# Five late weight and input items in memory of their own, and two output transfers on another queue

**Profiler page.** One profiled execution on the slowest core, in us unless ns is written; L12 is line 12 of the kernel. 1 busy time (PEld: TensorE's weight loads), 2 busy tenths in 40 slices (PEclk: granted clock), 3 DMA queues, 4 the chain that ended last, 5 costly groups with the idle time before them and its releaser, 6 DMA issues.

```text
span 218.4 us, 3574 instructions; the slowest of 8 cores (214.5 to 218.4 us)
## 1 busy us (share of the span) xinstructions
PE 194.1 (89%) x1126; PEld 128.0 (59%) x1126; DVE 87.8 (40%) x165; ACT 69.5 (32%) x152; POOL 43.6 (20%) x61
## 2 busy tenths in 40 slices
PE   7269999989999999999999589999999999776773
PEld 7147876846767777665754353454546696423451
DVE  0178994377636567622325462154320001214101
ACT  2394640377130437531227622230410016000100
POOL 5142766566004001300004630100000000100000
PEclk9757999999999999999999999999999999969997
DMA  5999999516969962992499952999959990999911
GB/s 112 260 326 323 363 332 338 206 42 210 303 227 251 296 254 96 309 303 90 183 299 291 341 213 63 314 270 323 330 197 284 294 362 30 294 287 312 350 75 48
DMA packets 8401, 53.49 MB, mean 245 GB/s; under 512 B 1088, under 2 KB 1472, under 8 KB 2368
## 3 DMA queue, kind: packets, MB, share of 16 engines
q1 hardware_dynamic: 7808, 52.47, 75.1%
q10 hardware_dynamic: 576, 0.81, 1.3%
HBM read 53.01 MB, written 0.26 MB: 244 GB/s over the span
## 4 chain that ended last, share of the span: by engine, by line
PE 75%; DMA 12%; DVE 5%; issue 4%; ACT 2%; DVEq 0%; SPq 0%; ACTq 0%
PE PS L1094 10%; PE PS L1098 9%; PE PS L1100 9%; PE PS L1099 9%; PE PS L1048 8%; DMA ring<-wst 8%; PE PS L1246 7%; PE PS L1106 4%; PE PS L1062 4%; DMA xw_sb<-xw 4%; PE PS L1088 2%; PE PS L1228 2%; PE PS L1053 2%; PE PS L1260 2%; PE PS L1057 2%
## 5 line engine op out<-in xcount | busy, mean ns | idle before, releaser
L1098 PE MATMUL PS<-kv_hi,hT_hi 128*128 128x512 f32 x64 | 27.3, 427 | 6.4 <-DVE hT_lo L771 6.4
L1099 PE MATMUL PS<-kv_lo,hT_hi 128*128 128x512 f32 x64 | 26.3, 411 | 0.0
L1100 PE MATMUL PS<-kv_hi,hT_lo 128*128 128x512 f32 x64 | 26.2, 410 | 0.0
L486 POOL TENSOR_SCALAR st<-st 128x4 f32<-128x4 f32 (+3 forms) x12 | 4.4, 366 | 105.4 <-DVE st L937 49.6
L1094 PE MATMUL PS<-ring,ho 128*64 128x512 f32 x96 | 23.0, 602 | 0.0
L1048 PE MATMUL PS<-ring,ho 128*64 128x256 f32 x160 | 19.0, 384 | 0.0
L1098 PEld LDWEIGHTS PS<-kv_hi,hT_hi 128*128 128x128 f32 x64 | 12.7, 198 | 9.7 <-issue 7.0
L918 DVE TENSOR_REDUCE st<-PS 128x1 f32<-128x512 f32 x12 | 8.3, 692 | 21.8 <-PE PS L1196 13.2
L689 ACT ACTIVATE Pr<-PS,st 128x512 f32<-128x512 f32 x12 | 8.2, 686 | 26.9 <-DVE st L918 25.1
L487 POOL TENSOR_TENSOR st<-st,half_pow 128x4 f32<-128x4 f32 (+3 forms) x12 | 15.4, 1285 | 1.8
L1048 PEld LDWEIGHTS PS<-ring,ho 128*64 128x64 f32 x160 | 10.8, 136 | 7.0 <-issue 2.4
(11 more groups left out here) (228 smaller groups left out, 300.6 us busy)
## 6 DMA issues: line engine op xcount, KB each, us to landing
ring<-wst SPq DMA_DIRECT2D x45, 1024.0 KB, 12.0
xw_sb<-xw SPq DMA_DIRECT2D x4, 512.0 KB, 9.5
ring<-xw SPq DMA_DIRECT2D x2, 1024.0 KB, 14.7
misc_sb<-misc SPq DMA_DIRECT2D x1, 800.0 KB, 17.3
late_sb<-late ACTq DMA_DIRECT2D x1, 384.0 KB, 7.4
xr_sb<-xr ACTq DMA_DIRECT2D x1, 256.0 KB, 2.7
out<-acc SPq DMA_DIRECT2D x4, 64.0 KB, 2.0
w_sb<-w ACTq DMA_DIRECT2D x1, 128.0 KB, 8.9
```

Of the source, the lines that this page charges most:

```text
L1098: pe.matmul(o, s[0], m[0], start=start, stop=False)
L1099: pe.matmul(o, s[0], m[1], start=False, stop=False)
L1100: return pe.matmul(o, s[1], m[0], start=False, stop=stop)
```

**Old kernel.**

- time before, median of 3 runs: 219.55 us (219.02 to 219.74)
- the profiled execution's own time: 220.63 us
- its span, slowest core (core 7): 218.4 us (the cores: 214.5 to 218.4)
- TensorE (PE) busy: 194.1 us, 89%
- VectorE (DVE) busy: 87.8 us, 40%
- ScalarE (ACT) busy: 69.5 us, 32%
- GpSimd (POOL) busy: 43.6 us, 20%
- moved by the DMA engines: 53.49 MB, mean 245 GB/s
- chain that ended last: PE 75%, DMA 12%, DVE 5%

**Task.**

```python
h = rms_norm(x, norm_g[l])
z = h @ w_in[l]
aq, ak, av, ag, bq, bkv, bbg, bg, cu, cg, mg = jnp.split(z, split_at, axis=-1)
...
oa = diff_attention(qa, ka, va, lam).transpose(0, 2, 1, 3)
oa = (rms_norm(oa, a_subln_g[l]) * (1.0 - lam_init)).reshape(Bn, S, BRANCH_WIDTH)
ya = (oa * jax.nn.silu(ag)) @ w_branch[l, 0]
...
ob = nsa_attention(qb, k_cmp, v_cmp, k_slc, v_slc, k_win, v_win, gates)
...
yb = (ob * jax.nn.silu(bg)) @ w_branch[l, 1]
oc = pool_mixer(cu, c_w[l], c_scale[l])
yc = (oc * jax.nn.silu(cg)) @ w_branch[l, 2]
g = jax.nn.sigmoid(mg.reshape(Bn, S, N_BRANCH, D))
merged = g[:, :, 0] * ya + g[:, :, 1] * yb + g[:, :, 2] * yc
x = x + merged @ w_out[l]
```

**Modification.** Five items (xt.0, xt.1, av.0, av.1, wb0.0) no longer go through the ring. Three have a place in `home_h`, which takes memory of `hT_hi` and `hT_lo` behind `oA`, and two in `home_kv`, which lies where `kv_hi` and `kv_lo` are. All five are issued at their old places in the stream, after one wait for `kv_made`. The other 40 items share the seven slots, so that each item behind xt.0 reuses the slot of another item than before. Two of the four output transfers are issued by ScalarE, as two steps at the end of its list; SyncE issues the other two.

```diff
+HOMES = ("xt.0", "xt.1", "av.0", "av.1", "wb0.0")
...
-    oas, otd, mtr 0, mtr 1
+    oas, otd, mtr 0, mtr 1, out 0, out 1
...
         ring = sb("ring", [P, NSLOT, ITEM], F32)
+        early = ExitStack()
+        home_kv = sb("home_kv", [P, 2, ITEM], F32, early)
+        early.close()
         kv_hi, kv_lo = sb("kv_hi", [P, NUNIT, UNIT], F32R), sb("kv_lo", [P, NUNIT, UNIT], F32R)
...
         oA = sb("oA", [P, 4, Q], F32, early)
+        home_h = sb("home_h", [P, 3, ITEM], F32, early)
         early.close()
...
-        def slot_of(name):
-            return STREAM.index(name) % NSLOT
+        RING = [n for n in STREAM if n not in HOMES]
+
+        def item(name):
+            if name in HOMES:
+                i = HOMES.index(name)
+                return home_h[:, i, :] if i < 3 else home_kv[:, i - 3, :]
+            return ring[:, RING.index(name) % NSLOT, :]
...
-            for n, name in enumerate(STREAM):
+            for name in STREAM:
+                src = wst[STREAM.index(name)]
+                if name in HOMES:
+                    sp.wait_ge(kv_made, KV_ALL)
+                    sp.dma_start(item(name), src).then_inc(home_in[HOMES.index(name)], 16)
+                    continue
+                n = RING.index(name)
                 if n >= NSLOT:
-                    was = STREAM[n - NSLOT]
+                    was = RING[n - NSLOT]
...
                     elif c == "wb0":
                         wait_own(sp, "wb0.1")
+                    elif c == "wo" and i >= 2:
+                        wait_own(sp, "wo.3")
                     else:
                         wait_own(sp, was)
...
             for h in range(2):
                 sp.wait_ge(out_done, h + 1)
-                for n in range(2):
-                    sp.dma_start(out[:, n * BW + h * HB:n * BW + (h + 1) * HB], acc[n * Q:(n + 1) * Q, h * HB:(h + 1) * HB]).then_inc(stored, 16)
+                sp.dma_start(out[:, h * HB:(h + 1) * HB], acc[0:Q, h * HB:(h + 1) * HB]).then_inc(stored, 16)
             sp.wait_ge(stored, 16 * 4)
...
+                elif kind == "out":
+                    act.wait_ge(out_done, a + 1)
+                    act.dma_start(out[:, BW + a * HB:BW + (a + 1) * HB], acc[Q:2 * Q, a * HB:(a + 1) * HB]).then_inc(stored, 16)
```

More of the change, by code:

```diff
@@ L34 @@
 ACT_ORDER = """
[L35 to L42, removed]
+    split sw 0, ssq 0, ssq 1, x 0, split sw 1, split sw 2, x 1, x 2, ssq 2, split sw 3, x 3, ssq 3, x 4, ssq 4, split sw 4,
+    split sw 5, x 5, ssq 5, ssq 6, x 6, split sw 6, split sw 7, x 7, sso, ssq 7, consts, qs bq, drain bbg, split cmp 0, kd sw 0,
+    kd sw 1, kd sw 2, rrow, kd sw 3, qtd bq, split cmp 1, split cmp 2, drain ag, ktd sw 0, split cmp 3, ktd sw 1, split ak 0,
+    ktd sw 2, qs aq, split ak 1, ktd sw 3, ex 4, split ak 2, split ak 3, qtd aq, ex 5, split ak 4, ptd 4, ex 6, cmpd 0, split ak 5,
+    cmpd 1, ptd 5, drain bg, drain cg, gtr bg, ex 7, split ak 6, ptd 6, ptd 7, split ak 7, ex 8, ptd 8, ex 9, kd ak 0, ex 10, ptd 9,
+    kd ak 1, drain mg0, ex 11, kd ak 2, ptd 10, ptd 11, kd ak 3, ktd ak 0, ktd ak 1, ktd ak 2, drain ph, ktd ak 3, xr, htr, phi2,
+    late, ex 0, kctr, ex 1, csc, drain mg1, ex 2, cpt, drain cu, ex 3, drain pool, gtr cg, pxd 0, pxd 1, drain mg2, pxd 2, pxd 3,
+    oas, otd, mtr 0, mtr 1, out 0, out 1
 """
@@ L268, in hybrid_trunk @@
         ring_in = [sem(f"ring_in{i}") for i in range(NSLOT)]
+        home_in = [sem(f"home_in{i}") for i in range(len(HOMES))]
         c_in = sem("c_in")
@@ L297, in linker @@
             return link
-        def slot_of(name):
-            return STREAM.index(name) % NSLOT
-        def wait_loaded(eng, name):
-            n = STREAM.index(name)
-            eng.wait_ge(ring_in[n % NSLOT], 16 * (n // NSLOT + 1))
+        RING = [n for n in STREAM if n not in HOMES]
[4 more added lines that the diff above has]
+            return ring[:, RING.index(name) % NSLOT, :]
+        def wait_loaded(eng, name):
+            if name in HOMES:
+                eng.wait_ge(home_in[HOMES.index(name)], 16)
+            else:
+                n = RING.index(name)
+                eng.wait_ge(ring_in[n % NSLOT], 16 * (n // NSLOT + 1))
         def wait_own(eng, name):
@@ L346, in raw_of @@
             name = f"{c}.{k // 4}"
-            return name, ring[:, slot_of(name), (k % 4) * UNIT:(k % 4 + 1) * UNIT]
+            return name, item(name)[:, (k % 4) * UNIT:(k % 4 + 1) * UNIT]
         def unit(c, k):
@@ L458, in _ @@
                     sp.wait_ge(sqx_done, k + 1)
-                sp.dma_start(ring[:, n % NSLOT, :], wst[n]).then_inc(ring_in[n % NSLOT], 16)
+                sp.dma_start(item(name), src).then_inc(ring_in[n % NSLOT], 16)
             for h in range(2):
                 sp.wait_ge(out_done, h + 1)
-                for n in range(2):
-                    sp.dma_start(out[:, n * BW + h * HB:n * BW + (h + 1) * HB], acc[n * Q:(n + 1) * Q, h * HB:(h + 1) * HB]).then_inc(stored, 16)
+                sp.dma_start(out[:, h * HB:(h + 1) * HB], acc[0:Q, h * HB:(h + 1) * HB]).then_inc(stored, 16)
             sp.wait_ge(stored, 16 * 4)
@@ L1026, in own_piece @@
                 c, i = chunk_of(name), int(name.split(".")[1])
-                w = ring[:, slot_of(name), :]
+                w = item(name)
                 bank = own_bank(c)
@@ L1066, in own_piece @@
                     for k in range(4):
-                        wk = ring[:, slot_of(f"wb0.{k // 2}"), :]
+                        wk = item(f"wb0.{k // 2}")
                         for n in range(2):
@@ L1083, in own_piece @@
                     for j in (2, 3):
-                        wk = ring[:, slot_of(f"wo.{j}"), :]
+                        wk = item(f"wo.{j}")
                         for kk in range(2):
@@ L1244, in _ @@
                         for t in range(NT):
-                            x_ = ring[:, slot_of(f"xt.{t // 2}"), (t % 2) * D + k * P:(t % 2) * D + (k + 1) * P]
+                            x_ = item(f"xt.{t // 2}")[:, (t % 2) * D + k * P:(t % 2) * D + (k + 1) * P]
                             ins = pe.matmul(PS[:, a, i * AH * Q:(i + 1) * AH * Q], x_, WT[:, t, :, :].rearrange("p h q -> p (h q)"),
@@ L1260, in _ @@
                                 ins = pe.matmul(bank[rows_(m), j * P:(j + 1) * P], PX[:, k, h * Q:(h + 1) * Q],
-                                                ring[:, slot_of(f"av.{k // 4}"), o:o + P], start=k == 0, stop=k == NK - 1)
+                                                item(f"av.{k // 4}")[:, o:o + P], start=k == 0, stop=k == NK - 1)
                     ins.then_inc(small_made, 1)
```

**Outcome.** New time over old: 0.9897, so faster.

| | before | after |
|---|---|---|
| time, median (lowest to highest) | 219.74 us (219.02 to 221.64, 9 runs) | 217.99 us (216.95 to 218.97, 9 runs) |
| ratio of after to before | | 0.9897, 95% interval 0.9865 to 0.9930 |
| span of the profiled execution, slowest core | 218.4 us (core 7) | 216.4 us (core 1) |
| the other cores' spans | 214.5 to 217.9 us | 212.7 to 216.0 us |

The change makes the kernel 1.0% faster. Executions in which one die was disturbed are left out of all ratios and means here.

The account below looks back on a forecast made before the run. TensorE was taken to set the pace over the last 80 us. Core 7 gains 1.1 + 0.5 = 1.6 us, but core 6 limits the slowest-core gain to 1.2 us: 219.55 to 218.4 us, range 217.3 to 219.5 us.

Parts of the forecast that it names:

- first and largest term: End of the stream, core 7: TensorE's 1.1 us wait for wo.3 before line 1088 goes.
- wo.3 is issued earlier and lands some 10 us ahead of its reader: Last ring item: waits for wb2.1's slot, used about 190 us, not wb0.0's at 203.7 us; lands some 10 us early.
- The output transfers, 0.5 us: After the last addition: two queues remove SyncE's second output issue from the path, saving 0.5 us.
- The slowest core gains 1.2 us, because core 6 does not wait for wo.3: Whole span: core 6 gains only 0.5 us, so the slowest core goes from 218.4 to about 217.2 us.
- The way to the other side: 144 to 190 us: earlier transfers delay cu or mg2 items or lower the clock, costing 2 us: 220.3 us; slower 0.08.

Follow-up runs that it names:

- the outputs alone: Kernel before with only two output transfers moved to ScalarE's queue, the five items still in the ring; 219.64 us, ratio 0.9964.
- the homes alone: Changed kernel with all four output transfers back on SyncE, the five items still out of the ring; 218.38 us, ratio 0.9908.

**Why the prediction was right.**

It forecast 218.4 us, with a range of 217.3 to 219.5 us; 217.99 us was measured, against 219.74 us before (ratio 0.9897). It was nearer in the time than in the gain: it took off 1.15 us, and the medians differ by 1.75 us, the ratio makes it 2.3 us. The mechanism of the first and largest term was right; the sizes of two others were not.

**The main cause.** The largest part of the gain that the runs show is TensorE's wait for the last of the 45 items, wo.3, which is gone: 0.8 us in the mean of the eight cores, where the outputs brought 0.35 us. Before, its ring slot came free only when wb0.1 had been used, it was issued at 203.8 us and landed 6.6 us later, 1.1 us after TensorE could have used it; six of eight cores waited for it, 0.6 to 1.9 us. With the five items out of the ring it is issued at 190.0 us and no core waits. The homes with the output transfers left as they were took 218.38 us (0.9908); one home in place of five, for wb0.0 alone, which also frees wo.3 from that slot, took 218.51 us (0.9888); and the changed kernel with wo.3 held until wo.0 had been used took 223.93 us, every core waiting 3.2 to 3.5 us. With one home wo.3, the end of the stream, landed at 205.7 us on the slowest core, where it was 200.3 us with five and 210.4 us before, and the ratio was that of the change: a stream that is early as a whole is not what the gain needs.

**wo.3 is issued earlier and lands some 10 us ahead of its reader.** Right: 190.0 us, landing at 200.3 us for a reader at 209.5 us on the slowest core. The prediction put the wait down to the late slot alone. Held again until wb0.1 had been used, with every other item early, wo.3 landed in 4.6 to 5.9 us instead of 6.1 to 7.4 us on the cores that had waited, and only two cores waited, 0.4 us each. So the late slot and the transfers queued ahead of wo.3 made the wait together; taking away either one takes away nearly all of it.

**The output transfers, 0.5 us.** The mechanism was right and the size too large: the stretch from the end of the last addition to the end of the span went from 2.9 to 2.55 us, 0.35 us (on one core of the execution before it was 4.0 us, with one issue of 1.6 us). One issue of 0.55 us is off the path, but the transfer issued by ScalarE took 2.2 us to land, SyncE's 2.0 us. With the outputs alone the mean core span fell by 0.33 us. The Trainium skill, page "DMA: Bandwidth & Descriptors", section "Issuing engines are not separate DMA queues", says that issuing from several engines saves only the time of the issue itself. The trace agrees, with 0.35 us saved where an issue took 0.55 us.

**The slowest core gains 1.2 us, because core 6 does not wait for wo.3.** This term was too small: the mean span of the slowest core went from 218.65 to 216.28 us, 2.4 us (with the kernel before from other executions than those timed beside the change), and the medians of the time differ by 1.75 us. Core 6 was taken as if it were always the slow one without a wait. What made it slow was its clock. The matmuls on wb1 of core 6 and, below, of core 5 in the profiled execution before:

```profile
192.05 6.44 PE L1062 MATMUL PS<-ring,oBg 128*64 128x512 f32 x16
...
191.38 3.65 PE L1062 MATMUL PS<-ring,oBg 128*64 128x512 f32 x16
```

The same 16 matmuls, behind the same idle time of 2.69 us of TensorE, ran at a granted clock of 1.2 GHz for much of their time on the one core and at 2.4 GHz on the other: 2.8 us between two cores, more than the whole change brings, and the cores with the lower mean clock are others from one execution to the next. On the eight cores these 16 matmuls took 4.87 us in the mean before and 4.59 us after, 4.53 us with the outputs alone and 4.05 us with the homes alone: no order that follows the wait. A sum for the slowest core of one execution is then worth less than the mean over the cores. For the mean over all cores of all executions the sum would have been: waits for wo.3 and, on one core, for wb0.1 (7.7 us on eight cores, 0.96 us each), and 0.35 us of the outputs, 1.3 us. Measured: 1.95 us (216.70 to 214.75 us).

**What stays open** are the 0.6 us between the two. Some tenths of them may be the executions: those of the kernel before, from which the 216.70 us come, were slower than those timed beside the change (mean time 220.52 against 220.07 us). And the clock goes with the rest. The mean granted clock was 0.9692 before and 0.9724 after, which over 215 us makes 0.7 us if all of it tells on TensorE. This is an estimate, and at the upper end: among the executions of one kernel 0.001 of clock goes with about 0.1 to 0.2 us. Taken off in the same way for every kernel, it leaves gains that match the waits and output stretches of the traces:

| kernel | mean clock | gain in mean core span | gain less the clock's part | waits and outputs, from one trace each |
|---|---|---|---|---|
| the change | 0.9724 | 1.95 us | 1.3 us | 1.3 us |
| the five homes, outputs as before | 0.9718 | 1.49 us | 0.95 us | 0.96 us |
| the outputs alone | 0.9688 | 0.33 us | 0.4 us | 0.35 us |
| the change, wo.3 held until wb0.1 had been used | 0.9711 | 1.50 us | 1.1 us | 1.2 us |
| the change with one home | 0.9696 | 1.35 us | 1.3 us | 1.3 us |

Why the clock was higher in some kernels stays open: standard errors of 0.001 leave it as likely chance as an effect. In the profiled executions the last 32 matmuls took over 4.1 us on four cores before and on none after, which gave 0.7 us to the comparison of the two slowest cores; but none took it with the outputs alone either, where six cores wait, while with one home, where none waits, they took 4.0 us or more on four. So those 0.7 us of the two traces are not shown to be the change's.

**The way to the other side,** that earlier transfers run together with TensorE's densest stretch and delay cu or mg2 items or bring down the clock, did not occur: from 60 us on the only waits of TensorE for a transfer in the profiled execution after are for a ph item, 0.6 and 0.9 us on two cores, as before on two cores with 0.6 and 0.5 us; and the mean granted clock is not lower.

**What to carry to other kernels.**

A transfer that ends a stream is late by its slot and by its queue: look at when its slot comes free, at what stands ahead of it, and at how far its reader is; by the ratio of the times, one buffer taken out of the rotation at the right place did what five did. Where cores differ by a clock that falls on some of them by chance, work out what a change gives to the mean core and not only to the one that was slowest in the trace. With the outputs alone moved, waits of 0.6 to 1.4 us on TensorE cost their own length and no more; waits of 3.3 us cost 4.6 us in the mean, since the clock fell behind most of them.

**What the runs showed of the hardware.**

There is a third granted clock beside 1.2 and 2.4 GHz. Core 4 and core 3 of the changed kernel with one home, the same stretch (us, busy time and count of PE, PEld, DVE, ACT, POOL, then granted clock, DMA share, GB/s):

```profile
209.00:213.00 4.00, 4.00 (x34) 2.86 (x30) 0.42 (x1) 0.00 (x0) 0.00 (x0) 0.81 0.02 4
```
```profile
209.00:213.00 4.00, 3.06 (x30) 2.09 (x25) 0.85 (x2) 0.00 (x0) 0.00 (x0) 1.00 0.14 37
```

At 0.81 the last 32 matmuls took 4.41 us, at 1.00 3.65 us. Taken in stretches of 1 us it is 0.81 in each of the four on core 4, so it is a level and not a mean of the two others. Which cores of a profiled execution had it in their last matmuls: 0, 1, 6 and 7 before; 0, 1, 2 and 3 with wo.3 held until wb0.1 had been used; 0, 1, 4 and 5 with one home; none in the other four kernels. It came on neighbours in pairs, whether or not they had waited. On cores 4 and 5 of the kernel with one home it was there from 196 us on, but for some 3 us from 204 or 205 us in which the clock stood at 0.50 and the matmuls on wo.0 and wo.1 took 5.74 us instead of 3.67 us. The Trainium skill, page "TensorE: Matmul & The Clock Gate", section "Seeing it yourself", tells of a current limiter that takes a whole die to 13/16 of the clock, 81.2%. The level agrees with the 0.81 here; that it takes the whole die does not agree with the kernel before, where cores 2 and 3 kept 1.00 while 0 and 1 of the same die had 0.81.
